# Moving the first unit of the convolution's projection from one attention half to the other, in a two-block transformer on one core

## What was changed

The differential attention lists only the four `gate1` units. The grouped-query attention lists both units of `proj1` ahead of the rest, and the two quarters behind the differential tasks are those of `proj1`'s unit 0 instead of unit 1. The order of the units is the same; 16 instead of 20 quarters go over the 16 differential tasks (one each, where tasks 3, 7, 11 and 15 had two), and 36 instead of 32 over the 16 grouped-query tasks.

```diff
-        FILL = {"mem": (), "diff": (("gate1", 0, 4), ("proj1", 0, 1)),
-                "gqa": (("proj1", 1, 2), ("gate3", 0, 4), ("proj3", 0, 2), ("gate2", 0, 2))}
+        FILL = {"mem": (), "diff": (("gate1", 0, 4),),
+                "gqa": (("proj1", 0, 2), ("gate3", 0, 4), ("proj3", 0, 2), ("gate2", 0, 2))}
         AHEAD = {"mem": 0, "diff": 0, "gqa": 4}
...
                 def behind_diff():
                     first_scores(p + "gqa", gqa_parts)
-                    quarters("proj1", 1, 0, 2)
+                    quarters("proj1", 0, 0, 2)
```

## The program it belongs to

```python
def mixer_stream(parts, lp, cos, sin, ctx_kv, lam, lam_init):
    zf, zconv, zgq, zgk, zgv, zdq, zdk, zdv, zgate = parts
    y_four = fourier_mix(zf) @ lp["w_four"]
    y_conv = conformer_conv(zconv, ...) @ lp["w_conv"]        # (256, 512) @ (512, 1024)
    ...
    o_gqa = gqa_attend(q, k, v)                               # 8 heads of 64, softmax(q k) v
    o_diff = diff_attend(qd, kd, vd, lam)                     # 4 heads, two softmax maps each:
                                                              # (p[0] - lam * p[1]) @ v
    y_gqa = gqa_merge(o_gqa) @ lp["w_gqa"]
    y_diff = diff_merge(o_diff, lp["diff_norm"], lam_init) @ lp["w_diff"]
    gates = jax.nn.sigmoid(zgate.reshape(b, l, N_BRANCH, D_MODEL))
    ys = jnp.stack([y_four, y_conv, y_gqa, y_diff], axis=2)
    return jnp.sum(gates * ys, axis=2) @ lp["w_out"]
```

## Baseline

| | |
|---|---|
| median of 3 runs | 2204.16 us (2200.81 to 2211.51) |
| profiled execution | 2201.68 us, span 2199.8 us |
| TensorE, matmuls | 2100.1 us busy, 95% of the span |
| TensorE, weight loads | 1973.0 us, 90% (beside the matmuls) |
| VectorE | 1562.9 us, 71% |
| ScalarE | 1031.1 us, 47% |
| GpSimd | 312.9 us, 14% |
| granted clock, mean | 0.991 |
| moved by DMA | 397.42 MB, mean 181 GB/s |

### Profiler output for the unedited kernel

One profiled execution on the slowest core, in us unless ns is written; L12 is line 12 of the kernel. 1 busy time (PEld: TensorE's weight loads), 2 busy tenths in 40 slices (PEclk: granted clock), 3 DMA queues, 4 the chain that ended last, 5 costly groups with the idle time before them and its releaser, 6 DMA issues.

```text
span 2199.8 us, 41515 instructions
## 1 busy us (share of the span) xinstructions
PE 2100.1 (95%) x17009; PEld 1973.0 (90%) x17009; DVE 1562.9 (71%) x2072; ACT 1031.1 (47%) x1238; POOL 312.9 (14%) x292
## 2 busy tenths in 40 slices
PE   7899999899899999999999889999999988999998
PEld 6676898799899999999999878999999987899998
DVE  8988657688787655655579988675556998875554
ACT  4112636554664543534545556563355446544332
POOL 3762003200210100100201220110010122000000
PEclk9999999999999999999999999999999999999999
DMA  8688766665445565555666433555555642345552
GB/s 258 226 296 302 256 243 218 219 186 186 122 133 173 188 194 189 176 191 191 200 184 194 129 97 107 176 174 191 188 176 179 186 142 85 108 154 172 181 182 77
DMA packets 292260, 397.42 MB, mean 181 GB/s; under 512 B 9270, under 2 KB 257292, under 8 KB 285452
## 3 DMA queue, kind: packets, MB, share of 16 engines
q1 hardware_dynamic: 285620, 383.53, 53.4%
q0 software_dynamic: 3008, 5.56, 1.1%
q10 hardware_dynamic: 3480, 6.18, 0.8%
HBM read 387.53 MB, written 3.15 MB: 178 GB/s over the span
## 4 chain that ended last, share of the span: by engine, by line
PE 77%; DVE 13%; issue 3%; ACT 3%; DMA 2%; POOL 1%; DVEq 0%; SPq 0%; ACTq 0%; POOLq 0%
PE L L941 63%; PE M L941 4%; DVE w_rest L454 3%; PE L L1222 2%; PE L L1208 2%; PE M L1476 1%; PE L L1235 1%; DVE work L2783 1%; PE L L1291 1%; DMA raw<-in_w_in 1%; POOL m L862 1%; DMA gate<-in_mem 1%; ACT w_high L448 1%; DVE n_rest L2204 1%; PE M L1075 1%
## 5 line engine op out<-in xcount | busy, mean ns | idle before, releaser
L941 PE MATMUL L<-n_high,w_high 128*128 128x256 f32 x3104 | 875.7, 282 | 15.7 <-DVE w_rest L454 10.0
L941 PE MATMUL L<-n_rest,w_high 128*128 128x256 f32 x3104 | 865.9, 279 | 0.0
L941 PE MATMUL L<-n_high,w_rest 128*128 128x256 f32 x3104 | 865.9, 279 | 0.0
L454 DVE TENSOR_TENSOR w_rest<-raw,w_high 128x2048 fp32r<-128x2048 f32 x293 | 673.7, 2301 | 215.6 <-PE L L941 200.6
L448 ACT ACTIVATE w_high<-raw 128x2048 fp32r<-128x2048 f32 x293 | 561.1, 1916 | 342.6 <-PE L L941 316.1
L941 PEld LDWEIGHTS L<-n_high,w_high 128*128 128x128 f32 x3104 | 587.1, 189 | 33.3 <-issue 17.7
L941 PEld LDWEIGHTS L<-n_high,w_rest 128*128 128x128 f32 x3104 | 586.3, 189 | 0.0
L941 PEld LDWEIGHTS L<-n_rest,w_high 128*128 128x128 f32 x3104 | 584.8, 188 | 0.0
L941 PE MATMUL L<-hid_high,w_high 128*128 128x256 f32 x768 | 214.4, 279 | 4.2 <-DVEq L2689 4.2
L941 PE MATMUL L<-hid_high,w_rest 128*128 128x256 f32 x768 | 213.7, 278 | 0.0
L941 PE MATMUL L<-hid_rest,w_high 128*128 128x256 f32 x704 | 195.8, 278 | 0.0
(11 more groups left out here) (426 smaller groups left out, 2962.0 us busy)
## 6 DMA issues: line engine op xcount, KB each, us to landing
raw<-in_w_in SPq DMA_DIRECT2D x116, 1024.0 KB, 5.5
raw<-in_w_ffn SPq DMA_DIRECT2D x99, 1024.0 KB, 5.3
raw<-in_w_ada SPq DMA_DIRECT2D x32, 1024.0 KB, 6.6
raw<-in_w_out SPq DMA_DIRECT2D x16, 1024.0 KB, 4.9
raw<-in_w_gate SPq DMA_DIRECT2D x11, 1024.0 KB, 5.4
raw<-in_w_up SPq DMA_DIRECT2D x11, 1024.0 KB, 5.4
raw<-in_w_down SPq DMA_DIRECT2D x11, 1024.0 KB, 4.9
work<-in_w_ada SPq DMA_DIRECT2D x8, 1024.0 KB, 7.3
```

The source lines that it names most:

```text
L454: nc.vector.tensor_tensor(w_rest[:, u.first % 2, :], raw[:, u.first % 4, :], w_high[:, u.first % 4, :].bitcast(F32), ALU.subtract).then_in ...
L941: ins = mm(dst, a, b, start=first and i == 0, stop=last and i == 2, skip_group_check=skip)
```

## Measured

Slower: a run takes 0.53% more time than it did.

The kernel after takes 2218.69 us (median of 5 runs, 2214.05 to 2220.16), the kernel before 2205.61 us in the same comparison (2200.81 to 2211.51). The ratio is 1.0053, with a 95% interval of 1.0031 to 1.0075: slower by some 13 us. The profiled executions differ by 12.4 us of span.

A forecast was written before the change was run, and what follows sets the result against it. TensorE was taken to bound the grouped-query half, VectorE's softmax and split chain mostly the differential half. Per pass 5.5 us lost and 3.7 us regained leave 1.8 us; 3 x 1.8 = 5.4 us, giving 2209.5 us, between 2200 and 2219 us.

The forecast's parts named there:

- TensorE bounds the grouped-query half, so the unit costs 5.5 us there.: Grouped-query half of each full pass: TensorE has no gap to hide the moved unit, so the half grows by 5.5 us.
- Two merges of the unit move into VectorE's slack in the other half, at no price.: End of the differential half: two merges leave it for VectorE's slack in the grouped-query half, priced at nothing.
- The differential half is bound by VectorE's chain, and of the quarters most stand where TensorE waits anyway.: Differential half: TensorE works 51.0 of 64.5 us; three removed quarters stand mostly where it waits for VectorE anyway.
- One split gone from VectorE's loop saves 2.3 us a pass.: Differential loop: three unit ends instead of four fall inside, so one 2.28 us weight split goes, saving about 2.3 us.
- The last quarter stands on TensorE's own chain and saves 1.4 us more.: End of the differential half: one of two successive quarters, together 2.74 us on TensorE's chain, goes, saving 1.4 us.
- the case that nothing comes back from the differential halves and the others pay 16.5 us: Upper case: VectorE's chain absorbs every removed quarter, so the loss nears 3 x 5.5 = 16.5 us, 2220 us.
- slower by over 0.5%: Whole kernel: outcome class given chance 0.22, against 0.72 for within 0.5% and 0.06 for faster by over 0.5%.

## Looking back

### Why the prediction was right in direction and short in size

Main cause: a unit of 48 matmuls left a half that TensorE does not bound and went into one that it fills. The grouped-query halves grew by 21.9 us over three passes and the differential halves shrank by 7.0 us; their sum of 14.9 us, less 2.5 us of scatter in code that did not change, is the 12.4 us between the two profiled executions. Of the 21.9 us, 17.6 us are more matmul time and 4.2 us are new waits.

- "TensorE bounds the grouped-query half, so the unit costs 5.5 us there." The direction held, the term was mis-sized: each half grew by 7.1 to 7.5 us. The 1.8 us above the unit is a new wait of 1.3 to 1.5 us for a weight split of VectorE, and some 0.3 us more matmul time than 5.5 us. Moving that split ahead of a merge on VectorE took this wait away, brought one of half its size, and gave 2.5 us of the 21.9 us back; another spreading of the quarters only moved the wait. That each added quarter costs its matmul time is read from TensorE being busy for 93.35 of 93.42 us there before; no run left the added quarters out alone. Nine of twelve matmuls left out of the four quarters ahead of the half's first task gave back 7.4 us for 12.3 us of work, as TensorE then waited for VectorE at its start.
- "Two merges of the unit move into VectorE's slack in the other half, at no price." The premise was wrong. The merge began behind the first grouped-query score before as well (1305.28 against 1301.02 us), and the half has four merges in either kernel. One split, which had started 1.27 us ahead of the half, now lies wholly inside it: VectorE is busy for 76.2 us instead of 75.4 us. The new wait came up all the same, in a half 7 us longer, since TensorE reaches one unit before its split, behind a merge in VectorE's order, is done. A busy share says nothing of when an operation is due.
- "The differential half is bound by VectorE's chain, and of the quarters most stand where TensorE waits anyway." This held. With twelve matmuls added back at each of the four places the three halves took 161.6 us in all; the kernel after and three others with its code there took 160.5 to 164.1 us. With three quarters of those matmuls taken out of the kernel before they took 167.1 us against 169.1 us.
- "One split gone from VectorE's loop saves 2.3 us a pass." The mechanism held. With one such split cut from 2.28 to 0.42 us in the kernel before, and TensorE's work untouched, the halves fell from 169.1 to 162.4 us, about the length that the change gave them, and in x1, at full clock, the stretch around it fell by 1.88 us for the 1.86 us. The size is less sure: the change took 7.0 us off the three halves, but 3.9, 2.1 and 1.1 us off the single ones, and 1.9 us of the 7.0 us are those of the next step.
- "The last quarter stands on TensorE's own chain and saves 1.4 us more." This step failed. The stretch from the last differential scores to the first grouped-query score fell from 7.89 to 7.45 us in x0, since the last transposes then waited 0.55 us for VectorE; over the three passes it fell by 1.9 us where I had 4.2 us. The granted clock in x0's half also fell from 0.94 to 0.89 with the longer gaps; what that cost is not shown by itself. The page "TensorE: Matmul & The Clock Gate" of the Trainium skill, Part 1, says that the clock is gated between 1.2 and 2.4 GHz by how busy the engine has been; the trace agrees: behind a wait of 1.73 us matmuls started 0.21 us apart at a granted clock of 0.50, and 0.12 us apart at 1.00 shortly after.

Per pass this makes 7.3 - 2.3 = 5.0 us where I had 5.5 - 3.7 = 1.8 us. The forecast of 2209.5 us was too low by 9.2 us: 5.4 us more than before were forecast and 13.1 us measured. The 2218.69 us lie 0.3 us inside the range of 2200 to 2219 us, and that is partly luck. Its top is near the 2220 us that I gave for the case that nothing comes back from the differential halves and the others pay 16.5 us. That is not what happened: 7.0 us came back, and the others paid 21.9 us. The ratio of 1.0053 falls in the class "slower by over 0.5%", to which I had given 0.22; with an interval of 1.0031 to 1.0075 the runs don't settle on which side of 0.5% it lies.

### What to carry to other kernels

Filler work for TensorE belongs where its waits are: in a half bound by a softmax chain 48 more matmuls cost nothing that could be measured, and in a half without gaps they cost 5.8 us of matmul time and the waits that they bring up, 1.3 to 1.5 us here. Work on the other engines that comes with a filler unit is priced by itself: in the softmax-bound half one weight split of 2.28 us on VectorE was worth more than all 48 matmuls of TensorE. And before an operation is said to have moved, its start is looked up in the trace: the merge that I moved on paper had stood in the other half all along. The page "Perfetto Trace Analysis" of the Trainium skill, Optimization Strategy, says that the most contended engine can change from one regime of a kernel to the next and that interleaving regimes may then help; the two halves here are such regimes (TensorE busy for 93.35 of 93.42 us in one and for 49.20 of 61.76 us in the other, where VectorE has 49.49 us), and the kernel before, 13 us faster, already had the better mix.

### What the runs showed of the hardware that was not expected

- VectorE's split of 256 columns took 0.42 us, where I had estimated 0.3 us by proportion from 2.28 us for 2048. The page "VectorE: DVE Perf Modes" of the Trainium skill, in its section on the TRN2 errata, gives (N + 151) cycles at 0.96 GHz for an fp32 addition of two tensors, measured there at 512 and 2048 columns. An estimate from it for this subtraction is 0.42 us and 2.29 us, and the trace agrees with both (0.42 us, and 2.28 to 2.29 us).
- Code that is the same in all variants scatters: all but the six halves took 1763.4 to 1773.7 us in the eight traces, 10 us apart. A difference of a few microseconds between whole times of single runs is therefore no evidence here. The three differential halves took 160.5 to 164.1 us in the four traces that share the code of after there, clear of the 169.1 us of before and the 167.1 us of before with less TensorE work.
- The grouped-query halves, where TensorE has almost no gap, scattered less: 264.9 us before, and 266.5 and 264.9 us in the two variants of before; 286.7 us after, and 286.4 us in the variant of after whose grouped-query code is the same.
